# Three reorderings in a two-block transformer kernel: modulation halves, one weight split, and window copies

**Profiler page.** One profiled execution on the slowest core, in us unless ns is written; L12 is line 12 of the kernel. 1 busy time (PEld: TensorE's weight loads), 2 busy tenths in 40 slices (PEclk: granted clock), 3 DMA queues, 4 the chain that ended last, 5 costly groups with the idle time before them and its releaser, 6 DMA issues.

```text
span 3128.6 us, 37290 instructions
## 1 busy us (share of the span) xinstructions
PE 2872.3 (92%) x15950; PEld 2013.4 (64%) x15950; DVE 1077.5 (34%) x2064; ACT 747.1 (24%) x1305; POOL 504.6 (16%) x503
## 2 busy tenths in 40 slices
PE   6989898899969899979998996999999989999997
PEld 4777655445547665765644554888875556788876
DVE  4973300000034544330000003433356654433334
ACT  4142210111123144321111112332201165321323
POOL 0000132323210033112332221000033041000000
PEclk9999999999989999979999997999999999999998
DMA  7613899999952133259999994232311201232321
GB/s 271 201 44 130 322 386 403 402 389 398 407 191 68 56 108 108 81 206 368 411 418 402 402 414 163 81 108 94 111 58 55 96 19 55 94 98 91 108 83 46
DMA packets 143404, 621.56 MB, mean 199 GB/s; under 512 B 14447, under 2 KB 95471, under 8 KB 109568
## 3 DMA queue, kind: packets, MB, share of 16 engines
q0 software_dynamic: 40160, 403.75, 32.0%
q1 hardware_dynamic: 101920, 210.35, 19.7%
q10 hardware_dynamic: 1152, 4.98, 0.4%
HBM read 612.73 MB, written 29.36 MB: 205 GB/s over the span
## 4 chain that ended last, share of the span: by engine, by line
PE 73%; DMA 15%; DVE 6%; ACT 2%; issue 2%; POOL 1%; SPq 0%; DVEq 0%; POOLq 0%; ACTq 0%
PE ps L92 70%; DMA ring<-in_exp_up,wix 13%; PE ps L95 2%; DVE scr L114 2%; DVE scr L106 1%; ACT hT L98 1%; DVE scr L120 1%; DMA scr<-in_mod_w 1%; DMA ring<-in_mod_w 1%; DVE ring_r L106 1%; DMA ring<-in_exp_down,wix 0%; DVE hT_r L106 0%; POOL ring L135 0%; DVE scr L117 0%; DVE hT L114 0%
## 5 line engine op out<-in xcount | busy, mean ns | idle before, releaser
L92 PE MATMUL ps<-ring_r 128*128 128x512 f32 (+1 forms) x2688 | 778.7, 376 | 22.4 <-DVE hT_r L106 21.7
L92 PE MATMUL ps<-ring,scr 128*64 128x512 f32 (+4 forms) x3072 | 700.8, 572 | 85.1 <-DMA ring<-in_exp_up,wix 64.5
L92 PEld LDWEIGHTS ps<-ring_r 128*128 128x128 f32 x2688 | 496.8, 191 | 129.9 <-issue 35.2
L92 PEld LDWEIGHTS ps<-ring,scr 128*64 128x64 f32 (+2 forms) x3072 | 256.3, 146 | 440.7 <-issue 434.2
L92 PE MATMUL ps<-hT_r,ring_r 128*128 128x512 f32 (+1 forms) x1256 | 472.8, 376 | 0.0
L92 PE MATMUL ps<-scr,ring 128*128 128x128 f32 (+1 forms) x2784 | 332.4, 282 | 20.5 <-DMA ring<-yrows 16.7
L92 PEld LDWEIGHTS ps<-scr,ring 128*128 128x128 f32 x2784 | 320.2, 194 | 30.4 <-issue 28.3
L106 DVE TENSOR_TENSOR scr<-scr,ps 64x512 f32<-64x512 f32 (+1 forms) x76 | 52.5, 690 | 782.2 <-ACT scr L98 454.2
L92 PE MATMUL ps<-scr_r,ring_r 128*128 128x512 f32 x1312 | 306.7, 390 | 0.3 <-issue 0.3
L92 PEld LDWEIGHTS ps<-scr_r,ring_r 128*128 128x128 f32 x1312 | 246.3, 188 | 52.3 <-issue 0.5
L92 PEld LDWEIGHTS ps<-hT_r,ring_r 128*128 128x128 f32 x1256 | 240.5, 191 | 43.4 <-issue 1.8
(11 more groups left out here) (147 smaller groups left out, 2570.0 us busy)
## 6 DMA issues: line engine op xcount, KB each, us to landing
ring<-in_ffn_w SPq DMA_DIRECT2D x66, 1024.0 KB, 5.5
ring<-in_mod_w SPq DMA_DIRECT2D x12, 2048.0 KB, 8.2
ring<-in_mod_w SPq DMA_DIRECT2D x16, 1024.0 KB, 5.1
ring<-in_exp_up SPq DMA_DIRECT2D x4, 2048.0 KB, 13.3
ring<-in_exp_down SPq DMA_DIRECT2D x4, 2048.0 KB, 8.6
scr<-in_mod_w SPq DMA_DIRECT2D x8, 1024.0 KB, 7.8
ring<-in_exp_gate SPq DMA_DIRECT2D x4, 2048.0 KB, 12.1
ring<-in_w_in SPq DMA_DIRECT2D x4, 2048.0 KB, 8.3
```

The costliest lines, as they stand in the source:

```text
L92: return self.real.matmul(o, l, r, start=start, stop=stop) if self.real else Quiet()
```

**Starting point.**

| what | value |
|---|---|
| median of 3 runs | 3130.35 us (3129.04 to 3137.6) |
| the profiled execution: time, span | 3130.35 us, 3128.6 us |
| TensorE busy | 2872.3 us (92%) |
| VectorE, ScalarE, GpSimd busy | 1077.5, 747.1, 504.6 us (34%, 24%, 16%) |
| chain that ended last | TensorE 73%, DMA 15%, VectorE 6%, ScalarE 2% |
| mean granted TensorE clock | 0.953 of full speed |

**Task.**

```python
def fourier_conv_mixer(h, w_in, conv_w, conv_b, conv_g, w_out):
    p = h @ w_in
    pa, pu, pg = jnp.split(p, [A_WIDTH, A_WIDTH + B_WIDTH], axis=-1)
    ya = jnp.fft.fft2(fa, axes=(1, 3), norm='ortho').real     # fa: pa in 4 groups of 128
    u = pu * jax.nn.sigmoid(pg)
    u = depthwise_conv(u, conv_w) + conv_b                    # 31 taps over the tokens
    yb = jax.nn.silu(rmsnorm(u, conv_g))
    return jnp.concatenate([ya, yb], axis=-1) @ w_out

# first block: modulation vectors (shift, scale, gate) = silu(c) @ mod_w + mod_b,
#   x = x + g1 * fourier_conv_mixer(rmsnorm(x) * (1 + sc1) + sh1), then a routed mixture of experts,
#   then a layer with attention and a second mixture of experts
# second block: x + 0.5 swiglu, x + [sparse attention | state space mixer] @ w_out, x + 0.5 swiglu, gate
#   the compressed branch of the attention takes windows of 32 tokens of keys (kc) and values (vc),
#   adds position vectors and puts them through a small MLP
```

**Patch.** Three places change. In TensorE's first product the first two modulation halves move from between the k tiles to behind the product, where the third already stands. On VectorE the lower part of weight job 5 is made behind convolution 2 and no longer ahead of it. In the second mixer VectorE makes the windows of kc and vc right behind the four tiles of unit 1, inside the loop over the projections, and no longer behind the last turn of the queries. No operation is added or removed.

```diff
@@ pe_fourier, first_gated
                     x = mm3(e, o[:, 0:n], parts(("f", 0), 128 * kt + c), f_in(kt, a, n), kt == 0, kt == 7)
                     if kt == 7:
                         x.then_inc(*ps.fill(which, 0, a))
-                if kt in (2, 5):
-                    mods(0, kt // 3)
-            mods(0, 2)
-            mods(0, 3)
+            for g in range(4):
+                mods(0, g)
             wr.done(("f", 0), "f_up", 0, 512)
@@ dve_fourier
         part_lower(e, ("f", 4))
         gated(3)
+        conv(2)
         part_lower(e, ("f", 5))
-        conv(2)
         conv(3)
         part_lower(e, ("f", 6))
@@ dve_mixer2
             if late:
                 turn_late(late)
             s5(j)
+            if wi == 1 and m == 3:
+                e.wait_ge(*dve_step.of("rope2", 1, 1))
+                windows(0, Mx.kc)
+                e.wait_ge(*ps.emptied("mx", 1, 3))
+                windows(1, Mx.vc)
         turn_late((0, 3, Mx.qT[3]))
-        e.wait_ge(*dve_step.of("rope2", 1, 1))
-        windows(0, Mx.kc)
-        e.wait_ge(*ps.emptied("mx", 1, 3))
-        windows(1, Mx.vc)
```

**After the run.** The edit cost 0.72% of the run time.

| | before | with the change |
|---|---|---|
| median | 3131.75 us (4 runs) | 3155.61 us (4 runs, 3151.24 to 3161.16) |
| ratio | 1 | 1.0072, 95% interval 1.0055 to 1.0087 |
| profiled execution: span | 3128.6 us | 3159.2 us |
| TensorE, VectorE busy | 2872.3, 1077.5 us | 2880.5, 1093.0 us |

The change makes the kernel slower by 0.72%, 22.5 us by the ratio (17 to 27 by the interval). The two profiled executions differ by 30.6 us. Cut at three matmuls that both have (the norm sum of the convolution, the first product of the second mixer and its 280-wide product), this is +9.7 us in the first mixer, +7.3 us in expert layers and attention, +11.5 us in the second mixer and +2.1 us behind it.

A forecast was written before the change was run, and what follows sets the result against it. TensorE was taken to set the pace from 50.8 to 138 us, VectorE's two convolutions from 138 to 199 us. Halves 5.5, weight part 4.3 and windows 1 sum to about 10.8 us, giving 3141 us, range 3135 to 3147.

The forecast's parts named there:

- moving them up gains nothing: Second mixer: the 18.2 us of small VectorE operations ran beside TensorE's 15.3 us product, whose first branch was ready before it ended.
- at the new place VectorE has idle time: Second mixer, loop over the projections: VectorE has idle time where the windows are moved to; no size of its own.
- The 1 us for the two engines beside each other: Second mixer, windows at the new place: a slower GpSimd beside VectorE may cost 1 us.
- Modulation halves: First mixer, TensorE's first product: third half starts 4.1 us later, colder clock adds 1 to 2; about 5.5 us passed on.
- Lower weight part behind convolution 2: First mixer: TensorE's product waits 6.9 us longer, ScalarE's 3.15 us slack absorbs some; 4.3 us in the sum.
- The two moves in the first mixer: First mixer, modulation halves and lower weight part together: 5.5 and 4.3 us, forecast at 9.8 us.

**Why the prediction was wrong: the windows met GpSimd.**

**The main cause.** The change costs 22.5 us (17 to 27) of 3131.75, and about 11 us of it (11.5 in the profiled execution, 11.0 by a run of this move alone) come from moving the 64 window additions of VectorE into the loop over the projections, a move that the prediction priced at 1 us. At the new place GpSimd was making the operators of the state space work, and each window that met one of its operations lasted until just after that operation's end: 1.1 to 1.4 us, where a window takes 0.27 us alone. The 64 windows grew from 18.2 to 35.0 us, and TensorE, which needed VectorE's next work, stopped for 9.05 us. Three pieces of evidence stand behind this: the windows moved up alone, with all else as before, took 35.0 us and made the kernel 11 us slower; with GpSimd's operations cut to a sixteenth or less they took 18.4 us at that place, and the loss in the second mixer was gone (from its first product to the 280-wide one it took 156.5 us, and 157.3 in the kernel before); with the windows back at the end and the other two moves kept, that stretch took 157.3 us again, where the whole change made it 168.8.

**How 17 us on VectorE became 11.5 us.** Behind the windows stand VectorE's turns of the keys of unit 2 (ks, kw; the rotation by position), which empty PSUM banks, the stores that TensorE writes its products to. TensorE took the bank of the first of these turns again for the third one, eight banks later; with windows of 18.4 us (GpSimd cut short) VectorE emptied it 8.4 us ahead of need, with 35.0 us it came 9.05 us late. TensorE also went on at a lower clock behind the stop, as the next rows show, those of the kernel after (the granted clock is the third number from the end): in 2454 to 2458 us it was 0.50, the turn's two matmuls took 2.08 us in place of 1.02 and the 16 behind them 3.29 in place of 1.95, which makes the other 2.4 us.

```profile
2438.00:2445.00 7.00, 7.00 (x16) 2.83 (x16) 6.81 (x13) 0.00 (x0) 4.24 (x4) 1.00 0.01 2
2445.00:2454.00 9.00, 0.01 (x1) 0.00 (x0) 8.55 (x32) 0.60 (x1) 0.00 (x0) 0.69 0.36 127
2454.00:2456.00 2.00, 1.94 (x3) 0.90 (x4) 1.97 (x5) 0.00 (x0) 0.00 (x0) 0.50 0.00 0
2456.00:2458.00 2.00, 2.00 (x11) 2.00 (x10) 1.93 (x4) 0.00 (x0) 0.00 (x0) 0.50 0.00 0
```

**The step that failed.** The prediction said of the windows that moving them up gains nothing, that at the new place VectorE has idle time and that a slower GpSimd beside it may cost 1 us. That nothing is gained held: TensorE's first pause in the products that read the windows was 4.91 us before and 4.83 after, though the windows were long done by then. The idle time was read rightly too: with GpSimd's operations cut short, windows of 18.4 us fitted into it. The 1 us for the two engines beside each other is the term that failed: it measured about 11 us, and it was looked for on the wrong side, in GpSimd, whose twelve operations in a row took 15.8 us beside the windows and 16.4 us before, while VectorE's windows waited. The trace of the kernel before showed such waiting in the timelines of VectorE and GpSimd at that very place:

```profile
2383.28 0.68 DVE L106 TENSOR_TENSOR ring<-ring 128x512 f32<-128x512 f32 x1
2384.00 0.69 DVE L106 TENSOR_TENSOR ring<-ring,scr 128x512 f32<-128x512 f32 x1
...
2407.45 1.01 DVE L106 TENSOR_TENSOR ring<-ring 128x512 f32<-128x512 f32 x1
2408.49 1.42 DVE L106 TENSOR_TENSOR ring<-ring,scr 128x512 f32<-128x512 f32 x1
...
2407.99 1.38 POOL L106 TENSOR_TENSOR scr<-scr,xT 128x512 f32<-128x512 f32 x1
2409.44 1.38 POOL L106 TENSOR_TENSOR ring<-scr,xT 128x512 f32<-128x512 f32 x1
```

With GpSimd idle the two operations of a turn took 0.68 and 0.69 us; beside GpSimd the same two took 1.01 and 1.42. GpSimd waited there as well: its two operations shown took 1.38 us, and 1.05 each in the kernel after, where they stood beside windows. Seventeen GpSimd operations lay beside the moved windows, each good for one window at some 1.25 us in place of 0.27: 17 times 0.98 is 16.7 us, where the runs show 16.8. The Trainium skill, in "SBUF — State Buffer", section "Who interferes with whom", says that VectorE and GpSimd have one pair of SBUF ports in common, that `tensor_scalar`, and operations with two inputs in SBUF, are among those of VectorE that can meet GpSimd there, and that whichever starts first holds it for its whole instruction while the other blocks. The trace agrees: windows of 1.3 to 1.4 us beside GpSimd operations of 1.3, of 1.1 beside those of 1.05, and 0.27 us without. The runs show the waiting itself; that it is a port that is waited for, no run here shows.

**Modulation halves: the mechanism held, the size nearly.** The prediction saw a stop of TensorE for the third half's transfer, 4.1 us and 1 to 2 us of cold clock, 5.5 together, all passed on. With the whole change TensorE waited 4.43 us at a transfer of 1 MB that could be issued only after the first half's matmuls, and VectorE's last gating came 5.1 us later; with the halves alone moved it was 6.2 us, with a longer stretch at the lower clock behind the stop (6.3 us against 3.4).

**Lower weight part behind convolution 2: held.** The prediction had 4.3 us: TensorE's product would wait for the later lower part, and idle time of ScalarE would take up some of the delay. TensorE waited 6.80 us for the lower part, its product ran 2.7 us longer at the lower clock behind the stop, ScalarE worked through its 24 copies 1.7 us faster once they lay ready, and its 3.15 us of idle time was used up: 6.8 + 2.7 - 1.7 - 3.15 is about 4.6 us at the norm sum. This move was not run alone; with the halves alone at 5.1 to 6.2 us, 3.5 to 4.6 us of the first mixer's 9.7 are left for it.

**What the sum was.** The two moves in the first mixer were forecast at 9.8 us and cost 10.3 us (6 to 14) when run without the windows; the whole was forecast at 10.8 us and cost 22.5. The direction was right; the time, 3155.6 us, lies above the range of 3135 to 3147 us because of the windows: without their 11 us it would lie inside. The +7.3 us in the expert layers and attention of the profiled run are put down to no move: that stretch, which has the same work in all six profiles, took between 2111 and 2125 us in them.

**What to carry to other kernels.**

Before work is moved into idle time of VectorE, look at what GpSimd does in that stretch: count its operations, and price one short VectorE operation at one GpSimd operation for as long as they overlap, as it was here. Look then at the first thing behind the moved work that empties a PSUM bank, and count how many banks TensorE takes until it needs that one again. Work that TensorE does between k tiles may look like filler and yet be what lets the next transfer start, as the first modulation half was here: moving it later moves the transfer too.

**What the hardware showed unexpectedly.**

The two engines went in lockstep: 17 of the 64 windows took 1.1 to 1.4 us, one for each GpSimd operation, and GpSimd lost nothing by it. Beside the wider operations of the turns both engines waited: GpSimd's first two 512-wide operations took 1.38 us there in the kernel before, and 1.05 us beside windows in the kernel after:

```profile
2424.97 1.05 POOL L106 TENSOR_TENSOR scr<-scr,xT 128x512 f32<-128x512 f32 x1
2426.10 1.05 POOL L106 TENSOR_TENSOR ring<-scr,xT 128x512 f32<-128x512 f32 x1
```

By size, a 64x62 addition of 0.27 us was lengthened almost five times, and a 128x512 one of 0.69 us to twice its length (1.42 us).
